# Layer 1's scan tables made in layer 0's merge and parked in DRAM, in a two-layer decoder step on eight cores

## The chip, the cores and the metric

The kernel runs on all 8 cores of one Trainium2 chip, one program on every core. Each core takes one of the eight prompt sequences (2048 positions) and 16 of the 128 sample sequences (8 positions each): 2176 columns of 1024 channels. The metric is the device time of the slowest core in microseconds (us).

## The reference, cut to what matters

Two layers of the same form. In each, `x @ w_in` feeds three branches (a state-space scan, a gated mix, a causal pooling) and three gates; the gated branches are summed and multiplied with `w_o` (the merge), added to x and normalised; a convolutional feed-forward network and a second norm follow. The change concerns the tables of the scan, which depend on weights alone:

```
dt = exp(log_step);  mag = exp(a_re * dt)
ab_re, ab_im = mag * cos(a_im * dt), mag * sin(a_im * dt)
k = ((ab - 1) / a)                     (complex)
bb = k * b                             (complex, [groups, states, channels])
h[t] = ab * h[t-1] + bb @ u[t];   y[t] = Re(c @ h[t]) + d * u[t]
...
merged = sum_i sigmoid(gate_i) * (y_i @ w_br_i)
x1 = LN(alpha*x + merged @ w_o);  x_out = LN(alpha*x1 + ConvFFN(x1))
```

The kernel runs the scan over blocks of 8 positions. For that it needs powers 0 to 8 of `ab` (`pr`, `pi_`), and two big tables of bf16: `CA` (c times ab to the powers 1 to 8) and `XT` (bb times ab to the powers 7 to 0), each [128, 2, 16, 16, 8].

## The kernel before, in words

Everything stays in SBUF as columns of `xb`; the engines' programs are written out by hand, each in its own order, with semaphores between them. For one layer, every engine runs its part of the branches (`pe_branches`, `act_branches`, `dve_branches`, `pool_branches`, `sp_branches`), then of the merge (`pe_merge` and so on), of the first norm, the feed-forward, and the second norm. Nothing reorders these queues.

The start of the branches, in the order of the queues:

- PE (TensorE): `first_up` (32 matmuls of 512 columns, tile 0 of the scan's input u), `UP(1)`, `KP` (taps of a short filter, from `CA`), `UP(2)`, `REORDER(0)` (u sorted into blocks), `XTR` (32 transposes that turn `XT` into `Xt`), then `X(0)`, the first of eight scan stages, `VP(0)`, `Y(0)` and so on. Its results outside the scan go to a ring of four PSUM banks: a bank is filled again only when the result that lay four places before has been read out.
- ACT (ScalarE): `table_angles` (exponents and sines), `taps_c` (small bf16 copies, which wait for VectorE's `bb`), `u_evict(0)`, `u_evict(1)` (copies out of the ring), `rotation(0)`, `u_evict(2)`, `uu_evict(0)`, `xt_evict` (eight copies of `Xt`), `rotation(1)`, `magu_fill`.
- DVE (VectorE): `angles`, `powers`, `kb_products` (small operations), then four `table_part`s of three operations on 2048 elements each for `CA` and `XT`, with `rot_angles`, `k_rows`, `rot_finish` between them, then the scan stage `S(0)`.
- Pool waits in layer 1 for `d_st` (the stores of the second norm's last units, which lie where later buffers go) and issues the loads of `w_g`, `wtm`, `w_p`.
- SP writes the filter taps `kz` to DRAM and reads them back as `traw`, which ScalarE turns into `Tt` (`t_order`) for `Y(n)`.

The merge has 40 steps, of a channel group and a column tile each: steps 4 to 39 follow the branches. A step has three products, each a gate (8 matmuls) and a branch (2 or 4), so a step on 512 columns has 34 matmuls and the one on the 128 sample columns the same 34, short ones. ScalarE takes a tanh of each gate, VectorE multiplies and adds (five operations a step). PE may be four products ahead: the gate of product g waits for tanh g-4, its branch for product g-4's multiplication (`th_done` and `mul_done`). Steps 6, 9, 14, 19, 24 are the short ones up to step 25.

In the second norm of layer 0, `sp_norm` stores the results unit by unit (`put`); after unit 11 it loads layer 1's parameters (`load_params`: `bc`, `h0t`, `bct`), when the last product has been made. Pool loads `w_first` for layer 1 at the same point.

## Time and profile before

| what | before |
|---|---|
| median of 3 runs | 2231.42 us (2227.93 to 2579.95) |
| profiled execution | 2229.36 us |
| its span on the slowest core (core 3) | 2227.8 us |
| spans of all cores | 2220.1 to 2227.8 us |
| granted TensorE clock, mean of each core | 0.954 to 0.960 |
| DMA: mean rate | 78 GB/s |

The profile is of one execution on core 3. Times in it are us from the start of the span; steps 4 to 39 of layer 0's merge are from 268 us to about 490 us, layer 1 begins at about 1111 us.

### The profile page before, as it was taken

The page shows a single profiled execution, that of the slowest core. Times are in us where ns is not written, and L with a number is a line of the kernel's source. Part 1 is how long each engine was busy: PE and PEld are TensorE (multiplying, and loading weights), DVE is VectorE, ACT ScalarE, POOL GpSimd, SP SyncE. Part 2 cuts the span into 40 slices and gives each one's busy share as a digit, 9 for nine tenths or more (in the row PEclk, how much of TensorE's full clock was granted, in tenths as well). Part 3 has the DMA queues.
Part 4 walks back from the last instruction along what each step waited for, and adds up shares of the span by engine and source line. Part 5 has one row for each costly group of instructions (what it writes and reads, how often), then busy time and mean ns, then how long its engine had stood idle before and what let it go on. Part 6 is the DMA issues. An engine that isn't in the chain of part 4 may idle for free.

```text
span 2227.8 us, 36386 instructions; the slowest of 8 cores (2220.1 to 2227.8 us)
## 1 busy us (share of the span) xinstructions
PE 2033.5 (91%) x12416; PEld 1000.1 (45%) x12416; DVE 1525.5 (68%) x2324; ACT 1006.6 (45%) x1629; POOL 176.6 (8%) x230
## 2 busy tenths in 40 slices
PE   5798999999699999899857989999997999998996
PEld 2454454444244444444524544444443444444444
DVE  7767454447899999724587765444477999995335
ACT  3645332337655555324446453332375555552335
POOL 3001000002200000001210010000022000000000
PEclk9898999999799999999978989999998999999998
DMA  9316263122244322104241271711322444211142
GB/s 163 71 39 139 64 126 60 40 82 89 97 80 77 67 41 44 60 29 152 80 110 43 51 169 21 152 36 38 105 86 81 84 76 72 43 33 60 38 142 86
DMA packets 108464, 173.95 MB, mean 78 GB/s; under 512 B 44510, under 2 KB 73406, under 8 KB 105436
## 3 DMA queue, kind: packets, MB, share of 16 engines
q0 software_dynamic: 20768, 70.46, 18.4%
q1 hardware_dynamic: 87516, 101.17, 14.3%
q8 instruction: 103, 1.69, 0.3%
q14 instruction: 77, 0.63, 0.1%
HBM read 192.45 MB, written 50.06 MB: 109 GB/s over the span
## 4 chain that ended last, share of the span: by engine, by line
PE 53%; DVE 20%; issue 17%; ACT 7%; DMA 1%; POOL 1%; DVEq 0%; ACTq 0%; POOLq 0%
PE ps L1354 16%; PE ps L2068 14%; DVE y L2030 8%; PE ps L1367 7%; PE ps L2051 4%; ACT y L1981 3%; PE ps L441 3%; DVE gb L1996 3%; PE ps L485 1%; DVE xh L1601 1%; PE ps L1724 1%; DMA xb<-xq 1%; DVE gbf L161 1%; PE ps L1490 1%; PE ps L472 1%
## 5 line engine op out<-in xcount | busy, mean ns | idle before, releaser
L1944 PE MATMUL ps<-xb,wup 128*128 128x512 bf16 x2816 | 625.8, 380 | 39.2 <-DVE y L2030 37.7
L1944 PEld LDWEIGHTS ps<-xb,wup 128*128 128x128 bf16 x2816 | 271.1, 98 | 373.8 <-issue 65.2
L2030 DVE SCALAR_TENSOR_TENSOR y<-ps,spm,y 128x1023 f32<-128x1023 f32 (+1 forms) x352 | 426.5, 1273 | 11.1 <-ACT y L1981 11.1
L2068 PE MATMUL ps<-gb,wdn 128*128 128x512 bf16 (+1 forms) x1760 | 328.3, 349 | 13.2 <-DVE y L2030 13.2
L1380 ACT ACTIVATE th<-ps,halfb 128x512 f32<-128x512 f32 (+1 forms) x240 | 149.6, 623 | 357.1 <-PE ps L1354 357.1
L1354 PE MATMUL ps<-xb,wm 128*128 128x512 bf16 (+1 forms) x1440 | 293.5, 347 | 0.0
L2068 PEld LDWEIGHTS ps<-gb,wdn 128*128 128x128 bf16 x1760 | 158.3, 98 | 182.6 <-issue 17.9
L1392 DVE SCALAR_TENSOR_TENSOR mA<-th,ps 128x512 f32<-128x512 f32 (+1 forms) x160 | 97.3, 608 | 176.4 <-PE ps L1367 167.9
L1981 ACT ACTIVATE y<-ps,spm 128x1024 f32<-128x1024 f32 x176 | 210.5, 1217 | 0.1
L1354 PEld LDWEIGHTS ps<-xb,wm 128*128 128x128 bf16 x1440 | 130.3, 98 | 135.9
L1956 ACT ACTIVATE y<-y 128x1024 f32<-128x1024 f32 x88 | 92.9, 1056 | 120.9 <-DVE y L2037 120.9
L2051 PE MATMUL ps<-mg,wo 128*128 128x512 bf16 (+1 forms) x640 | 119.3, 347 | 0.0
L1996 DVE TENSOR_TENSOR gb<-y,y 128x1024 bf16<-128x1024 f32 x88 | 107.9, 1226 | 9.5 <-DVE ys L2019 0.5
L1354 PE MATMUL ps<-xb,wf 128*128 128x512 bf16 (+1 forms) x480 | 102.0, 357 | 6.5 <-ACT sg L857 3.6
L1392 DVE SCALAR_TENSOR_TENSOR mB<-th,ps 128x512 f32<-128x512 f32 (+1 forms) x80 | 48.6, 607 | 71.3 <-ACT th L1380 62.7
L1807 DVE SCALAR_TENSOR_TENSOR xy<-xy,ps 128x512 f32<-128x512 f32 x32 | 21.6, 685 | 98.6 <-PE ps L2068 56.8
L2051 PEld LDWEIGHTS ps<-mg,wo 128*128 128x128 bf16 x640 | 57.5, 98 | 60.9
L1979 ACT COPY csp<-ps 128x2 f32<-128x2 f32 x88 | 14.1, 161 | 143.6 <-PE ps L1944 133.7
L441 PE MATMUL ps<-xb,w_first 128*128 128x512 bf16 (+1 forms) x256 | 54.5, 378 | 21.8 <-ACT ust L758 16.1
L485 PE MATMUL ps<-w_p,xb 128*128 128x512 bf16 x272 | 68.0, 408 | 3.9 <-DVE hso L1028 3.1
L1354 PEld LDWEIGHTS ps<-xb,wf 128*128 128x128 bf16 x480 | 44.2, 100 | 55.9 <-issue 13.4
L1897 POOL DMA_DIRECT2D wup<-w_up x38 | 20.1, 528 | 539.1 <-PE ps L1937 539.1
(322 smaller groups left out, 2565.8 us busy)
## 6 DMA issues: line engine op xcount, KB each, us to landing
wup<-w_up POOLq DMA_DIRECT2D x44, 512.0 KB, 5.2
wm<-w_m POOLq DMA_DIRECT2D x12, 1088.0 KB, 8.8
res<-xh SPq DMA_DIRECT2D x24, 512.0 KB, 2.6
wdn<-w_dn POOLq DMA_DIRECT2D x22, 512.0 KB, 7.4
xy<-res SPq DMA_DIRECT2D x20, 512.0 KB, 6.9
dz<-zst SPq DMA_DIRECT2D x16, 512.0 KB, 4.1
zf<-dz SPq DMA_DIRECT2D x16, 512.0 KB, 5.8
res<-xy SPq DMA_DIRECT2D x16, 512.0 KB, 2.7
```

The source lines that it names most:

```text
L441: i = pe.matmul(b[:, 0:n], w[:, k, j0:j0 + 128], xb[:, k, c0:c0 + n], start=k == 0, stop=k == KC - 1)
L1354: x = pe.matmul(bank(2 * loc % 8)[:, 0:n], w[:, 8 * br + k, :], xb[:, k, c0:c0 + n], start=k == 0, stop=k == KC - 1)
L1367: x = pe.matmul(bank((2 * loc + 1) % 8)[:, 0:n], w[:, koff + k, :], y, start=k == 0, stop=k == nk - 1)
L1380: A.ok(act.activation(th[g % 4][:, 0:n], bank(2 * loc % 8)[:, 0:n], AF.Tanh, bias=halfb[l][:, 8 + br * 8 + dc:9 + br * 8 + dc], scale=0.5) ...
L1392: V.ok(dve.scalar_tensor_tensor(b if i == 0 else a, th[g % 4][:, 0:n], 1.0, bank((6 * s + 2 * i + 1) % 8)[:, 0:n], ALU.add, ALU.mult), mul ...
L1944: x = pe.matmul(slot(nn)[:, 512 * hf:512 * hf + 512], w[:, k, j, :], xb[:, k, c0:c0 + 512], start=k == 0, stop=k == KC - 1)
L1956: A.ok(act.activation(g, g, AF.Gelu_apprx_tanh), gelu_done)
L1981: A.ok(act.activation(yv[set_of[(kind, p)]][j][:], slot(use + j)[:], AF.Identity, bias=sp_[:, SP_CB + ch:SP_CB + ch + 1], scale=taps(ch)[2 ...
L1996: V.ok(dve.tensor_tensor(gb[:, phys(p), c0:c0 + (128 if kind == "S" else 1024)], a, b, ALU.mult), mult_done)
L2030: tok[j] = V.ok(dve.scalar_tensor_tensor(y, slot(use + j)[:, 0:1024 - sh], taps(ch)[2 - sh], y, ALU.mult, ALU.add), tap_done if sh == 2 el ...
L2051: x = pe.matmul(pb, wo[:, k, dc * 128:(dc + 1) * 128], mg[:, k, c0:c0 + n], start=k == 0, stop=k == KC - 1)
L2068: x = pe.matmul(pb, wdn[:, k, dc * 128:(dc + 1) * 128], gb[:, phys(k), c0:c0 + n], start=k == 0, stop=k == NPAIR - 1)
```

## The change

- Layer 0 makes its own tables as before. Functions take a set of tiles (`Small`) so that the same code serves a second set, `next_set`, placed where the first norm's first buffers go later.
- In layer 0's merge: ScalarE does `table_exp` after step 4, `table_mag` after 5, `table_sin` after 6, `taps_c` after 9; VectorE does `angles` after step 5, `powers` after 7, `kb_products` after 8, and after each of steps 10 to 25 one `next_piece` (three operations on 512 elements, a quarter of a part of a table). SP loads `bc` of layer 1 first, and stores each piece, the small tables and the taps to DRAM tensors (`park`, `park_b`, `park_s`); VectorE's piece k waits until piece k-2 is stored. Only then SP goes on to the first norm's loads.
- In layer 0's second norm SP loads them back: after unit 11 `tables_back` (four small ones, `CA`, `bbz`, `cb0`) ahead of `h0t` and `bct`; after unit 12 it waits for the last statistics and loads `XT`. `bc` is no longer loaded there.
- In layer 1, PE does `XTR` directly after `UP(1)`, ahead of `KP`. ScalarE does `u_evict(0)`, waits for `d_st` and `xb_done`, and does `rotation(0)` ahead of `u_evict(1)`. VectorE does `rot_angles(0)`, waits for the same two, `rot_finish(0)`, `rot_angles(1)`, then the eight copies of `Xt` (ScalarE's before), then `k_rows`, then `S(0)`.
- Some semaphores are joined: `h0t` and `bct` share one, `wpl` is counted with the bands.

The core of the diff:

```
-        ring = u_banks(0) + u_banks(1) + [("k", 0, 0)] + u_banks(2) + uu_banks(0, 8)
-        ring += [("xt", u, 0) for u in range(8)]
+        xt_banks = [("xt", u, 0) for u in range(8)]
+        ring = u_banks(0) + u_banks(1) + (xt_banks if l else []) + [("k", 0, 0)] + u_banks(2) + uu_banks(0, 8)
+        ring += [] if l else xt_banks
...
+    def tables_back():
+        sp.dma_start(out=tn[:, 3], in_=park_s[:, 304:320]).then_inc(d_back["small"], 16)
+        sp.dma_start(out=pr[:].rearrange("p a b -> p (a b)"), in_=park_s[:, 0:144]).then_inc(d_back["small"], 16)
+        sp.dma_start(out=pi_[:].rearrange("p a b -> p (a b)"), in_=park_s[:, 144:288]).then_inc(d_back["small"], 16)
+        sp.dma_start(out=mag8[:], in_=park_s[:, 288:304]).then_inc(d_back["small"], 16)
+        sp.dma_start(out=CA[:].rearrange("p r a c t -> p (r a c t)"), in_=park[:, 0:2].rearrange("p k q x -> p (k q x)")).then_inc(d_back["CA"], 16)
+        sp.dma_start(out=bbz[:].rearrange("p r a c -> p (r a c)"), in_=park_b[:, 512:1536]).then_inc(d_back["CA"], 16)
+        sp.dma_start(out=cb0[:].rearrange("p r a c -> p (r a c)"), in_=park_b[:, 0:512]).then_inc(d_back["CA"], 16)
...
             first_up()
             UP(1)
+            if l:
+                XTR()
             KP()
             UP(2)
             REORDER(0)
-            XTR()
+            if l == 0:
+                XTR()
             X(0)
...
@@ act_branches
+                u_evict(0)
+                act.wait_ge(d_st, 128)
+                act.wait_ge(xb_done, 40)
+                rotation(0)
+            else:
+                table_exp(own_set)
+                table_mag(own_set)
+                table_sin(own_set)
+                taps_c(own_set)
+                u_evict(0)
             u_evict(1)
-            rotation(0)
+            if l == 0:
+                rotation(0)
             u_evict(2)
             uu_evict(0)
-            xt_evict()
+            if l == 0:
+                xt_evict()
             rotation(1)
...
+        def table_part(t, k, a0, na, out, w, s):
...
+            x, y = [q[:, a0:a0 + na].unsqueeze(3).to_broadcast([128, na, 16, 8]) for q in (x, y)]
+            u, v = [q[:, a0:a0 + na, rg].unsqueeze(2).to_broadcast([128, na, 16, 8]) for q in (u, v)]
+            vtt(w[0], x, u, ALU.mult)
+            V.ok(dve.tensor_tensor(w[1], y, v, ALU.mult))
+            V.own()
...
+        def next_piece(k):
+            if k > 1:
+                dve.wait_ge(d_made, 16 * (k - 1))
+            w = [v[:].rearrange("p (a c t) -> p a c t", a=4, c=16) for v in wt]
+            table_part(next_set, k // 4, 4 * (k % 4), 4, piece[k % 2][:], w, made)
...
@@ dve_branches
+                dve.wait_ge(d_back["small"], 64)
+                rot_angles(0)
+                dve.wait_ge(d_st, 128)
+                dve.wait_ge(xb_done, 40)
+                rot_finish(0)
...
             rot_angles(1)
-            need(dve, rsin_done, 2)
+            dve.wait_ge(rsin_done, 2 + 4 * l)
             V.own()
             V.ok(dve.memset(planes[:, :, :, 0:1], 0.0))
+            if l:
+                for u in range(8):
+                    filled(dve, "xt", u, 0)
+                    dve.tensor_copy(Xt[:, 2 * u:2 * u + 2].rearrange("p a r s -> p (a r s)"), rbank("xt", u, 0)).then_inc(xt_out, 1)
+                k_rows()
...
         def act_merge():
             for s in range(4, 40):
                 merge_tanhs(s)
+                if l == 0 and s == 4:
+                    need(act, ga_done, 17)
+                    table_exp(next_set)
+                if l == 0 and s == 5:
+                    table_mag(next_set)
+                if l == 0 and s == 6:
+                    table_sin(next_set)
+                if l == 0 and s == 9:
+                    taps_c(next_set)
 
         def dve_merge():
             for s in range(4, 40):
                 merge_sums(s)
+                if l == 0 and s == 5:
+                    angles(next_set)
+                if l == 0 and s == 7:
+                    powers(next_set)
+                if l == 0 and s == 8:
+                    kb_products(next_set)
+                if l == 0 and 9 < s < 26:
+                    next_piece(s - 10)
...
@@ first norm, SP
+                if l == 0:
+                    need(sp, ga_done, 17)
+                    sp.dma_start(out=next_set.bc[:], in_=bcin[1]).then_inc(d_bc, 16)
+                    need(sp, mag8_done, 1, 1)
...
+                    for k in range(16):
+                        sp.wait_ge(made, k + 1)
+                        if k:
+                            sp.wait_ge(d_made, 16 * k)
+                        sp.dma_start(out=park[:, k // 4, k % 4], in_=piece[k % 2][:].rearrange("p a c t -> p (a c t)")).then_inc(d_made, 16)
+                    sp.wait_ge(d_made, 256)
+                    sp.wait_ge(d_small, 48)
                 sp.wait_ge(br_full, 120 * l + 30)
...
@@ second norm, SP
                     if u == 11 and to_xb:
                         sp.wait_ge(prod_full, 40 * m + 40)
+                        tables_back()
                         load_params(l + 1)
+                    if u == 12 and to_xb:
+                        sp.wait_ge(stat_full, 10 * m + 10)
+                        sp.dma_start(out=XT[:].rearrange("p r a c t -> p (r a c t)"), in_=park[:, 2:4].rearrange("p k q x -> p (k q x)")).then_inc(
+                            d_back["XT"], 16)
```

## Rows read from the trace of the kernel before

**Rows 1.** The page's first part: busy us, share, instructions of PE.
```profile
PE 2033.5 (91%) x12416; PEld 1000.1 (45%) x12416; DVE 1525.5 (68%) x2324; ACT 1006.6 (45%) x1629; POOL 176.6 (8%) x230
```

**Rows 2.** Busy time by stretch; PEclk is the granted clock, then DMA share.
```profile
1121.00:1185.00 64.00, 34.66 (x288) 17.36 (x288) 51.90 (x63) 31.46 (x52) 7.28 (x13) 0.76 0.39 79
301.00:411.00 110.00, 110.00 (x596) 53.21 (x594) 53.85 (x90) 32.81 (x53) 3.69 (x7) 1.00 0.42 85
```

**Rows 3.** Timeline of PE, layer 1's start: start, duration, work, [idle before <-releaser].
```profile
1110.95 9.88 PE L453 MATMUL ps<-xb,w_first 128*128 128x512 bf16 x32 [2.54 <-DMA w_first<-w_in]
1136.95 8.83 PE L441 MATMUL ps<-xb,w_first 128*128 128x512 bf16 x32 [16.13 <-ACT ust L758]
...
1149.83 0.23 PE L616 MATMUL ps<-cb,bbz 128*32 128x16 bf16 x5 [4.04 <-DVE CA L984]
...
1161.14 3.51 PE L441 MATMUL ps<-xb,w_first 128*128 128x512 bf16 x8 [2.81 <-DVE kz L1009]
...
1172.34 4.01 PE L547 MATMUL ps<-ident,XT 128*128 128x128 bf16 x32 [0.79 <-ACT U L807]
1177.83 1.07 PE L571 MATMUL ps<-U,Xt 128*64 128x128 bf16 x16 [1.48 <-ACT Xt L791]
```

**Rows 4.** Timeline of DVE, layer 1's start.
```profile
1121.99 0.34 DVE L161 TENSOR_TENSOR tn<-spm,tn 128x16 f32<-128x16 f32 x1 [1.25 <-ACT tn L722]
...
1123.91 0.18 DVE L173 COPY tn<-yr 128x16 f32<-128x16 f32 x1
...
1132.50 0.43 DVE L161 TENSOR_TENSOR big<-tn,bc 128x256 f32<-128x256 f32 x1
...
1134.90 2.29 DVE L161 TENSOR_TENSOR big<-bc,pr 128x2048 f32<-128x2048 f32 x1
...
1149.79 1.23 DVE L161 TENSOR_TENSOR ry<-tn,iot 128x1024 f32<-128x1024 f32 x1
...
1160.37 0.62 DVE L1009 CAST kz<-ps 128x448 bf16<-128x448 f32 x1
...
1183.53 1.23 DVE L1051 TENSOR_TENSOR_SCAN tB<-magu,tA 128x512 f32<-128x512 f32 x1 [0.70 <-ACT magu L768]
```

**Rows 5.** Timeline of ACT, layer 1's start.
```profile
1120.84 0.88 ACT L1751 ACTIVATE gbf<-gbf,spm 128x128 f32<-128x128 f32 x2 [0.19 <-DVE gbf L161]
...
1134.94 1.26 ACT L737 CAST bbz<-bb 64x512 bf16<-64x512 f32 x2 [8.62 <-DVE bb L970]
1136.22 2.05 ACT L758 CAST ust<-ps 128x512 bf16<-128x512 f32 x4
...
1153.29 1.06 ACT L744 ACTIVATE rs<-ry 128x1024 f32<-128x1024 f32 x1 [6.82 <-DVE ry L161]
...
1173.52 4.06 ACT L791 CAST Xt<-ps 128x512 bf16<-128x512 f32 x8
1177.67 1.06 ACT L744 ACTIVATE rs_b<-ry_b 128x1024 f32<-128x1024 f32 x1
...
1183.96 1.28 ACT L777 ACT_TABLE_LOAD   x1
```

**Rows 6.** Busy time by stretch as in Rows 2, around the norm's end.
```profile
1118.00:1121.00 3.00, 2.82 (x14) 1.08 (x11) 2.36 (x4) 2.05 (x6) 2.10 (x4) 1.00 1.06 343
1123.00:1125.00 2.00, 0.00 (x0) 0.00 (x0) 1.38 (x8) 1.37 (x2) 0.00 (x0) 0.62 0.08 23
```

**Rows 7.** Timeline of POOL: the first load of layer 1.
```profile
1125.25 0.54 POOL L1182 DMA_DIRECT2D w_g<-w_in  x1 [2.94 <-DMA res_s<-gbf]
```

**Rows 8.** Timeline of PE in layer 0's merge: first gates of steps 8, 9, 10.
```profile
292.24 1.89 PE L1354 MATMUL ps<-xb,wf 128*128 128x512 bf16 x8
...
299.57 0.61 PE L1354 MATMUL ps<-xb,wf 128*128 128x128 bf16 x8
...
301.47 1.89 PE L1354 MATMUL ps<-xb,wm 128*128 128x512 bf16 x8
```

**Rows 9.** Timeline of DVE in layer 0's merge: the last sum of a full step.
```profile
300.77 0.69 DVE L169 SCALAR_TENSOR_TENSOR mg<-mA,mB 128x512 bf16<-128x512 f32 x1
```

More of the change, by code:

```diff
@@ L82, in own @@
             self.e.wait_ge(*self.newest)
-def tile_of(c0):
-    return min(c0 // 512, 4)
+Small = namedtuple("Small", "l tn xm yr mag s2 s3 q9 yi pr pi mag8 bb bc cb0 bbz e")
 def build_program():
```

277 lines of the change are left out of this document (153 added, 124 removed).

## The prediction

> **What bounds the kernel now.** I read the page's busy times first: TensorE works 91% of the span [rows 1], so a gain has to come from a place where it stands still. The table of busy time by stretch shows where: in the merge it is busy without a gap at full clock, VectorE at 49% beside it [rows 2]; in the 64 us after the second norm of layer 0 it is busy 34.66 us at a mean clock of 0.76, while VectorE has 51.90 us [rows 2]. The timeline of TensorE tells who holds it there: 16.13 us for ScalarE's copies of u, 4.04 us for CA, 2.81 us for the taps, and X(0) starts only at 1177.83 [rows 3]. Behind ScalarE stands VectorE: the copies of u queue behind bbz, which waited 8.62 us for bb [rows 5]. VectorE itself starts at 1121.99 and has no idle time until the transposes; twelve operations of about 2.29 us, a table part being three, are most of it [rows 4]. The first scan starts at 1183.53, held by magu from ScalarE [rows 4]. So layer 1's start hangs on VectorE's tables, and layer 0's merge on TensorE alone.
>
> **Removed in layer 1.** The small chain of VectorE lasted from 1121.99 to 1134.90, 12.9 us; the four parts are 12 x 2.29 = 27.5 us [rows 4]. ScalarE loses its share, and xt_evict of 4.06 us, which stood between the sorted u and rotation(1) [rows 5]. This doesn't come back one to one. I follow what is late next.
>
> **The new start of layer 1.** first_up ends at 1110.95 + 9.88 = 1120.8 [rows 3]; ScalarE leaves the norm at 1121.7 [rows 5]. u_evict(0) takes 2.05 us [rows 5], to 1124. Then both engines stop for d_st and the last copies into xb. The trace shows this time as the start of Pool's first load, which waited for the last store: D = 1125.25 [rows 7]. TensorE does UP(1) beside it, from 1122.7 to 1131.5 (8.83 us [rows 3]).
>
> From D: a table load of 1.28 us (a row of another load [rows 5]) and rotation(0). Its five operations take 5.2 us (from 1153.29 to 1158.44 before, as the first of them at 1.06 us says [rows 5]): D + 6.5. u_evict(1): D + 8.6. VectorE meanwhile: rot_finish(0) two operations, 2.0 us, which start after the third of the rotation, so they end at D + 6.5; rot_angles(1) 3.3 us (1149.79 to 1153.1 by its first operation of 1.23 and two more of 0.69 and 1.22 [rows 4]): D + 9.8. Then eight copies of Xt. The nearest row is the copy of 448 elements out of PSUM, 0.62 us [rows 4]; at a pitch of 0.61 us eight are 4.9 us: D + 14.8. XTR hides beneath them, four banks ahead. KP needs the fifth copy, takes 2 us (before 1149.83 to 1151.8 [rows 3]), and ends at D + 14.9; UP(2) follows, 6.9 us at full clock and 8.8 at half, I take 7.5: D + 22.4. k_rows (1 us) hides beneath UP(2). From the end of UP(2) (1161.14 + 3.51 = 1164.65 [rows 3]) to the start of xt_evict (1173.52 [rows 5]) were 8.9 us of copy, sort and copy, which stay: D + 31.3. There rotation(1) starts, before at 1177.67 [rows 5]; magu and the scan keep their distance of 5.9 us to it.
>
> With D unmoved, rotation(1) starts at 1156.6, a gain of 21.1 us. **D moves.** SP's queue gets CA (1.0 MB), XT (1.0), bbz and cb0 (0.4) and small ones, loses bc (0.5): about 2.0 MB more in front of the last stores, and XT goes in after unit 12, ahead of seven stores. The DMA engines have no room there: share 1.06 at 343 GB/s just ahead of the norm's end; they are idle again by 1123 to 1125, share 0.08 [rows 6]. 2.0 MB at 343 GB/s are 5.8 us. Up to 1.5 us of it fit into the gap between the last issue and D, so D moves by 4.3 to 5.8 us; the ends are 0 (the engines carry it beside the norm) and 8 us (the small transfers are slow, w_first is held up too). I take 4.5. The gain of layer 1 is 21.1 - 4.5 = 16.6 us, bounds 13 to 21. The parts behind the scan keep their order and distances: the read-back of the taps waits for the sorted u and moves with it; w_g and w_p are loaded from D on, long before VP(0).
>
> For transfers the Trainium skill (DMA: Bandwidth & Descriptors, "Two cost components") has a fit of 2.0 us plus bytes at 436 GB/s. By it, an estimate: 2.0 MB would move D by 4.6 us; the row's 343 GB/s is lower.
>
> **Added in layer 0's merge.** A full step lasts 299.57 - 292.24 = 7.33 us, a short one 1.90 [rows 8]. An operation of VectorE on 512 elements takes 0.69 us [rows 9]; a full step has five, with the gaps for its own results 3.9 us. A piece is three of them: 2.2 us, as the big ones are in proportion (2048 in 2.29 [rows 4], a quarter is 0.57 and the fixed part). Five steps are 4 x 7.33 + 1.9 = 31.2 us for TensorE; VectorE has 4 x 3.9 + 1.95 + 5 x 2.2 = 28.6. It fits, and TensorE may be four products ahead, so pieces cost nothing. The cover is thin: at 2.73 us per piece it is gone.
>
> The small chain is another matter. Powers took from 1123.91 to 1132.50, 8.6 us with its wait and one slow operation, about 6.4 us without; kb_products 2.4 us [rows 4]. Powers stands between step 7 and 8. Its last branch ends at 292.24, where step 8 begins [rows 8]; VectorE's three operations behind it, with tanh 21 a little late by two table loads, end step 7 at about 294.8, powers ends at 301.2, product 24's multiplication at 301.9. TensorE wants it for branch 28, in short step 9, at 300.6: 1.3 us idle. Then kb_products holds product 27 until 307.8, and branch 31 would start at 306.7: 1.1 us. Sum 2.4 us. On ScalarE: the exponents and sines are 0.3 us each, but function tables have to be exchanged; the trace has Sin, Gelu, Ln and Exp loads at 1.28 us and none between Gelu and tanh. If tanh is to be loaded again after the second exponent, tanh 18 is late and gate 22 stands 1.9 us, and all behind is 0.7 us worse: 5 us. Bounds 0 to 8; I take 3, nearer to the first, as there tanh needs one load back, behind the sines, and the trace shows functions that share one.
>
> [...] The Trainium skill (ScalarE: Activation LUTs, "What ACT_TABLE_LOAD costs") adds a drain of 1.38 us to each; in this trace the activation after the load at 1183.96 starts 1.29 us after it, without one [rows 5]. With the drain, an estimate, tanh 21 would be late by 2.8 us more and the merge's cost about 5 instead of 3.
>
> SP is moved as well: its loads for the first norm wait until piece 15 is stored, after step 25 instead of step 10. They are wanted after step 39, some 14 steps of 7.33 us later [rows 8]; hidden. Each store has a step's time to land; nothing else queues on SP there. The joined semaphores, Pool's clearing of bbz (1 us) and the new order of Pool cost nothing: nobody waits for them.
>
> **Sum.** -16.6 + 3 = -13.6 us. The profiled execution took 2229.36, so 2215.8; the median of the runs is 2 us above it. I predict 2217. The clock may add a little: TensorE's gaps at half clock are shorter.
>
> **Rivals.**
> 1. The wait for the stores takes the place of the wait for tables: if w_first and the stores share bandwidth so badly that D moves by 10 us, or the merge costs 9, the net is -11 + 3 or -16.6 + 9, about -8: 2223. For it: DMA share above 1 for 15 us. Against: DMA idle from 1123 on.
> 2. The transfers are hidden and the merge's stalls absorbed: -21 + 1, 2210. For it: CA goes in at 1103, before the norm's last stores, when the queues are nearly empty.
> 3. Slower: VectorE becomes the bound of steps 10 to 25. If a piece's operations with their broadcast operands cost what 1024 plain elements do (1.23 us [rows 4]), a piece is 3.8 us, VectorE has 17.6 + 19 = 36.6 us in five steps against 31.2; over 16 steps 17 us are lost, net about +3: 2234. It decides from 2.73 us per piece, and outweighs the gain from about 3.6. Against it: the 2048 ones ran at the plain pace.
>
> **Numbers.** Forecast (net -10 to -18) 0.62; rival 1 0.17; rival 2 0.12; rival 3 0.09. The range for 8 in 10 is 2209 to 2227: it takes the bounds of D and of the merge (-21 + 1, -13 + 8). 2% of the time, about what a measurement of this kernel can tell from no change, are 45 us; all cases lie within. Faster by more 0.01, within 0.97, slower by more 0.02.
>
> **What would show it.** Layer 1: w_g's load issued at about 1129 to 1131 less the shift of layer 0; TensorE's wait of 16 us ahead of UP(1) down to 2; X(0) some 39 us after ScalarE leaves the norm instead of 56 (1177.83 - 1121.7 [rows 3, 5]). Merge: two or three gaps of TensorE of 1 to 2 us between steps 6 and 10, none in 10 to 25, VectorE at about 90% there. I am wrong if the pieces open gaps in steps 10 to 25, if D moves by more than 8 us, or if something behind the first scan waits on a fixed time.

## The result, and the profile after

The changed kernel takes 2221.28 us (median of 8 runs), the kernel before, run beside it, 2230.94 us. The ratio is 0.9958, with a 95% interval of 0.9944 to 0.9973: 9.4 us gained, where 13.6 were forecast. The prediction was 2217 us, range 2209 to 2227. In some executions the cores of one die had a lower granted clock and took longer; the ratios leave these out, and the stretches below are of executions without them.

The profiled execution took 2220.86 us. The page's first part for it, to be read against [rows 1]: at this level the shares of the engines are nearly the same, and VectorE's instructions went from 2324 to 2368.

```profile
PE 2009.2 (91%) x12219; PEld 995.5 (45%) x12416; DVE 1534.8 (69%) x2368; ACT 1004.5 (45%) x1623; POOL 175.5 (8%) x230
```

So I cut every kernel's timelines at the same events and took the median over the eight cores, in us. "Norm's end" is the end of ScalarE's last row of layer 0's second norm; "last store" is the start of Pool's load of w_g, which waits for it. The feed-forward part ends with its last product; the 18.7 us from there to the norm's end are the same in both kernels and are not in the table.

| stretch | before | after | difference |
|---|---|---|---|
| start to the first gate of layer 0's merge behind the last GLU | 263.03 | 262.06 | -1.0 |
| merge, from that gate to the first output product | 220.66 | 222.19 | +1.5 |
| output product and first norm | 81.02 | 80.16 | -0.9 |
| feed-forward part of layer 0 | 532.71 | 534.56 | +1.9 |
| norm's end to last store | 3.26 | 10.35 | +7.1 |
| norm's end to the first scan (holds the row above) | 61.83 | 48.11 | -13.7 |
| first scan to the first output product of layer 1 | 411.93 | 412.36 | +0.4 |
| from there to the end | 632.94 | 635.34 | +2.4 |

The differences, that of the last store left out, add up to -9.4 us. Two rows are no finding: the first lasts 258 to 268 us from core to core, and the stretch behind the first scan 409 to 414. In all others the cores of the two kernels don't overlap. Layer 1's start won 13.7 us. Two stretches whose code is the same in both kernels, the feed-forward part and the end, lost 4.3 us of it. These I had not foreseen.

The timeline of TensorE in layer 1's start, after, core 6 (columns as in [rows 3]). The norm ends at 1121.10 here.

```profile
1120.18 1.89 PE L482 MATMUL ps<-xb,w_first 128*128 128x512 bf16 x8 [2.60 <-DMA w_first<-w_in]
1122.25 7.07 PE L470 MATMUL ps<-xb,w_first 128*128 128x512 bf16 x31 [0.17 <-ACT ust L798]
1139.40 2.05 PE L579 MATMUL ps<-ident,XT 128*128 128x128 bf16 x16 [10.09 <-ACT ust L798]
...
1148.09 6.85 PE L470 MATMUL ps<-xb,w_first 128*128 128x512 bf16 x31 [0.16 <-issue]
...
1165.44 0.64 PE L603 MATMUL ps<-U,Xt 128*64 128x128 bf16 x16 [2.23 <-ACT U L850]
```

The wait of 16.13 us [rows 3] is 0.17 us, X(0) starts 44.3 us after the norm's end instead of 56 (the forecast had 39). But there is a new wait of 10.09 us in front of the transposes, put down to ScalarE's second copies of u. The timelines of ScalarE, Pool and VectorE say what these wait for (against [rows 5], [rows 7] and [rows 4]):

```profile
1132.25 1.28 ACT L784 ACT_TABLE_LOAD   x1 [8.68 <-DMA res_s<-gbf]
...
1138.69 2.03 ACT L798 CAST ust<-ps 128x512 bf16<-128x512 f32 x4
...
1165.38 1.06 ACT L784 ACTIVATE rs_b<-ry_b 128x1024 f32<-128x1024 f32 x1
```

```profile
1132.61 0.54 POOL L1251 DMA_DIRECT2D w_g<-w_in  x1 [10.65 <-DMA res_s<-gbf]
```

```profile
1136.87 0.69 DVE L165 TENSOR_SCALAR rs<-rs 128x1024 f32<-128x1024 f32 x1 [13.03 <-ACT rs L787]
...
1142.55 4.88 DVE L1218 CAST Xt<-ps 128x512 bf16<-128x512 f32 x8
...
1171.24 1.22 DVE L1110 TENSOR_TENSOR_SCAN tB<-magu,tA 128x512 f32<-128x512 f32 x1 [1.23 <-ACT magu L811]
```

All three engines stand still for the last store of layer 0 (res_s from gbf). Pool's load behind it starts 11.5 us after the norm's end on this core; on core 3 of the kernel before it was 3.5 us [rows 5, 7].

Layer 0's merge in the timeline of TensorE, all its waits for VectorE, after, core 6:

```profile
297.06 0.38 PE L1436 MATMUL ps<-yc,wf 128*128 128x128 bf16 x4 [0.19 <-DVE mB L1461]
303.02 1.02 PE L1436 MATMUL ps<-yc,wm 128*128 128x512 bf16 x4 [0.90 <-DVE mB L1461]
397.56 1.02 PE L1436 MATMUL ps<-yc,wm 128*128 128x512 bf16 x4 [0.42 <-DVE mB L1461]
```

The first stands in step 9, the second near the start of step 10, the third in step 25. The table by stretch for steps 10 to 25 and the start of 26 (columns: PE, PEld, DVE, ACT, POOL, granted clock, DMA share, GB/s; against the second of [rows 2]): VectorE is busy 86.91 of 110 us, 79%, and TensorE 108.12.

```profile
301.00:411.00 110.00, 108.12 (x569) 51.95 (x577) 86.91 (x142) 33.92 (x54) 2.65 (x5) 1.00 0.43 84
```

### The profile page after: what moved, and what is told of

Same layout as the page of the kernel before. It is cut to its first block, busy times and chain, and to the rows that moved or that the text cites. A ratio compares the mean times of both kernels' runs of the same rounds, so it can differ in the third digit from the quotient of the medians.

```text
span 2219.3 us, 36327 instructions; the slowest of 8 cores (2206.8 to 2219.3 us)
## 1 busy us (share of the span) xinstructions
PE 2009.2 (91%) x12219; PEld 995.5 (45%) x12416; DVE 1534.8 (69%) x2368; ACT 1004.5 (45%) x1623; POOL 175.5 (8%) x230
## 3 DMA queue, kind: packets, MB, share of 16 engines
q1 hardware_dynamic: 91404, 106.48, 15.2%
## 4 chain that ended last, share of the span: by engine, by line
PE 51%; DVE 20%; issue 18%; ACT 7%; DMA 2%; POOL 1%; DVEq 0%; SPq 0%; ACTq 0%; another core or an unknown queue 0%; POOLq 0%
PE ps L1423 14%; PE ps L2177 14%; DVE y L2139 8%; PE ps L1436 6%; PE ps L2160 3%; ACT y L2090 3%; PE ps L470 3%; DVE gb L2105 2%; PE ps L514 1%; DVE xh L1705 1%; DMA xb<-xq 1%; PE ps L1833 1%; PE ps L1594 1%; DVE y L2146 1%; PE ps L501 1%
## 5 line engine op out<-in xcount | busy, mean ns | idle before, releaser
L2053 PE MATMUL ps<-xb,wup 128*128 128x512 bf16 x2748 | 620.3, 381 | 44.7 <-DVE y L2139 39.6
L2177 PE MATMUL ps<-gb,wdn 128*128 128x512 bf16 (+1 forms) x1730 | 328.0, 350 | 14.8 <-DVE y L2139 13.2
L514 PE MATMUL ps<-w_p,xb 128*128 128x512 bf16 x260 | 63.0, 397 | 5.8 <-DVE hso L1087 3.1
L161 DVE TENSOR_TENSOR mB<-mA,mB 128x512 f32<-128x512 f32 (+1 forms) x80 | 50.8, 635 | 10.1 <-DVE mA L1461 2.3
```

The source lines that it names most:

```text
L514: i = pe.matmul(b, xb[:, k, 128 * j:128 * j + 128], w_p[:, k], start=k == 0, stop=k == KC - 1)
L2053: x = pe.matmul(slot(nn)[:, 512 * hf:512 * hf + 512], w[:, k, j, :], xb[:, k, c0:c0 + 512], start=k == 0, stop=k == KC - 1)
L2177: x = pe.matmul(pb, wdn[:, k, dc * 128:(dc + 1) * 128], gb[:, phys(k), c0:c0 + n], start=k == 0, stop=k == NPAIR - 1)
```

## The experiments

Most kernels are the changed kernel with one edit; e9 and e14 join some of these, e12 is one half of the change, and e13 is the kernel before with an addition. The numbers are medians over eight cores as in the table.

| run | merge | feed-forward | last store | first scan | end | ratio to before (95%) |
|---|---|---|---|---|---|---|
| before | 220.66 | 532.71 | 3.26 | 61.83 | 632.94 | 1 |
| after | 222.19 | 534.56 | 10.35 | 48.11 | 635.34 | 0.9958 (0.9944 to 0.9973) |
| e1_xt_late | 222.19 | 534.80 | 9.83 | 47.63 | 634.75 | 0.9944 (0.9922 to 0.9965) |
| e2_all_late | 222.19 | 535.28 | 3.20 | 49.85 | 634.79 | 0.9958 (0.9940 to 0.9975) |
| e3_xtr_old | 222.19 | 534.79 | 10.61 | 46.18 | 635.44 | none |
| e4_evict_first | 222.18 | 534.58 | 11.35 | 37.24 | 635.16 | 0.9899 (0.9860 to 0.9937) |
| e5_double | 244.08 | 533.98 | 10.39 | 48.53 | 636.19 | none (one execution) |
| e10_ca_late | 222.19 | 535.18 | 8.47 | 46.80 | 635.49 | none (one execution) |
| e11_small_late | 222.19 | 534.56 | 9.38 | 47.54 | 635.73 | none (one execution) |
| e12_park_only | 222.20 | 535.02 | 3.39 | 62.33 | 635.30 | 1.0017 (1.0006 to 1.0028) |
| e6_chain_later | 220.66 | 534.98 | 11.74 | 49.74 | 635.44 | none (one execution) |
| e9_first_chain | 220.66 | 534.99 | 12.22 | 37.54 | 634.81 | 0.9907 (0.9889 to 0.9925) |
| e14_first_chain_ca | 220.66 | 535.05 | 9.48 | 38.11 | 634.62 | 0.9912 (0.9894 to 0.9929) |
| e13_padded | 220.66 | 533.69 | 3.93 | 62.88 | 633.50 | none (one execution) |

"Last store" differs between the cores of one run by up to 6 us (8.0 to 13.5 in the changed kernel), so a difference of 1 us in its medians is little evidence.

**XT behind the stores (e1_xt_late).**

```
-                    if u == 12 and to_xb:
+                    if u == 19 and to_xb:
                         sp.wait_ge(stat_full, 10 * m + 10)
                         sp.dma_start(out=XT[:]..., in_=park[:, 2:4]...)
```

> The load of XT alone is moved behind the last store of the second norm; all else is the changed kernel. Marks, medians of the eight cores: from ScalarE's last row of the norm to Pool's first load of layer 1 (call it D) 3.3 us before and 10.4 us changed; to the first scan 61.8 and 48.1 us. Theory (the stores wait for bytes in front of them): 1.0 MB less ahead of them, 2.5 to 3.5 us at the 290 to 400 GB/s that the trace of the changed kernel shows there; D 10.4 to about 7.4, first scan 48.1 to about 45, the time 3 us less, 2218. Rival (the small transfers or w_first hold the stores): D stays within 1 us and so does the time, 2221. Second rival (XT now comes too late): D falls, but TensorE waits for XT ahead of the transposes and the first scan stays at 48.

Measured: the last store moved by 0.5 us, from 10.35 to 9.83, and the first scan by as much. XT's megabyte, ahead of seven of the stores, is not what made them late. The ratio is 0.9944, 3 us under the changed kernel's, which is what the theory had for the time; but the intervals overlap, and the stretches show nothing of the way it named.

**Everything but the small transfers behind the stores (e2_all_late).**

```
                         tables_back()
-                        load_params(l + 1)
-                    if u == 12 and to_xb:
+                    if u == 19 and to_xb:
...
+                        big_back()
+                        load_params(l + 1)
```

Here tables_back loads tn, pr, pi and mag8 alone, and big_back CA, bbz and cb0.

> XT, CA, bbz, cb0 and the parameters h0t and bct are all loaded behind the last store; only the four small transfers stay ahead. Theory (bytes ahead of the stores): D falls from 10.4 to 3.3 to 4.5 us after ScalarE leaves the norm, as in the kernel before, SP's issues of the stores are short again, and since XT is wanted 7 us and CA 12 us after D, both are in time; first scan 48.1 to 41 to 42 us, the time 6 to 7 us less, 2214 to 2215. Rival (the bytes come back on the other side): w_g and w_p are loaded at the same time, XT lands after its transposes want it, the first scan gains 3 us or less, 2218.

Measured: the last store is back at 3.20 us, but the scan is at 49.85, 1.7 us later than in the changed kernel. The timeline of TensorE in this kernel, core 6, shows the same wait at a new place:

```profile
1141.76 0.24 PE L653 MATMUL ps<-cb,bbz 128*32 128x16 bf16 x5 [7.72 <-DMA cb<-park_b]
```

The transposes begin 10.0 us behind the norm's end instead of 17.2 (medians), and then the taps wait 7.72 us for cb0. Its list of transfers says why (name, size, time from issue to landing): behind the stores these loads share the queues with w_g and w_p.

```profile
CA<-park SPq DMA_DIRECT2D x1, 1024.0 KB, 13.6
...
cb<-park_b SPq DMA_DIRECT2D x1, 128.0 KB, 22.6
```

**CA alone, and the small ones alone, behind the stores (e10_ca_late, e11_small_late).**

```
e10:  u == 11: tables_back() without CA;    u == 19: the load of CA
e11:  u == 11: tables_back() with tn, CA, bbz, cb0;   u == 19: pr, pi, mag8
```

> Of the transfers for layer 1 only the 1.05 MB load of the table CA is issued behind the last stores of layer 0; the small ones, bbz, cb0 and XT stay where the changed kernel has them. In the changed kernel the last store lands 10.35 us after the norm, in the kernel before 3.26 us, with XT moved behind 9.8, with all but the small ones moved 3.2. If it is CA's bytes ahead of the stores, the last store now lands 4 to 6 us after the norm, and as the table lands 16 us after its issue instead, TensorE waits for it ahead of the taps; the first scan stays at 48 to 50 us after the norm. Rival: it is the count of transfers on SyncE's queue (seven more there, issues held for 1 to 3 us each), not bytes: then the last store stays at 9 to 10 us after the norm.

> Of the transfers for layer 1 the three small ones (pr, pi and mag8, rows of 576 and 64 bytes, 152 KB in all) are issued behind the last stores; CA, bbz, cb0 and XT stay. In the changed kernel they land 3 to 10 us after issue while the DMA engines show a full share at 113 to 153 GB/s. If short rows are what holds the queue, the last store lands 3 or more us sooner (7 us after the norm instead of 10.35), and the first scan comes as much sooner. Rival, which I hold likelier as the run with only the small ones left in front had its last store at 3.2: they cost nothing by themselves, the last store stays at 9.5 to 10.5, and the scan at 48.

Measured: 8.47 us with CA late, 9.38 with the small ones late, against 10.35. Neither theory of the first holds as written: CA's 1.05 MB are worth 1.9 us, not 4 to 6, and its count as one transfer doesn't explain them either. The small ones are worth 1.0 us at most, within the spread. Together with XT's 0.5 us that is 3.4 of the 7.1 us; the rest would be bbz, cb0 and the two parameter loads, or what all of them do together, and wasn't taken apart. In the changed kernel's own issues on SyncE's queue (start, duration; SPq) all nine loads stand ahead of the first store, and single issues take longer than the 0.43 us of the first ones, up to 1.33:

```profile
1104.27 0.43 SPq L240 DMA_DIRECT2D CA<-park  x1
1104.74 1.33 SPq L241 DMA_DIRECT2D bbz<-park_b  x1
...
1108.26 0.69 SPq L1765 DMA_DIRECT2D res<-gbf  x1
1109.04 0.77 SPq L1804 DMA_DIRECT2D XT<-park  x1
```

The issues are late only in part. Taken apart by time and not by transfer (medians over the cores), the last store's issue starts 0.1 us after the norm's end before and 2.3 in the changed kernel, and from there to its landing it takes 2.6 and 7.3 us. So 2.2 of the 7.1 us are a later issue, and 4.7 a longer way from issue to landing. With CA late (e10) the issue is back at 0.1 and the way still takes 7.4 us: the 1.9 us that it won are the issue's. With XT late (e1) they are 0.3 and 8.8.

The table by stretch of the changed kernel (same core and columns as above) shows how little got through at the start. The DMA engines have a share of about 1 but move 113 and 153 GB/s, where the row I had used for the price has 343 at the same share [rows 6]. In the kernel before, core 6, the stretches at the same distance from the norm's end (1100:1103 and 1103:1106) have 296 and 194 GB/s, at shares of 1.00 and 1.08.

```profile
1105.00:1108.00 3.00, 1.86 (x16) 1.62 (x16) 2.79 (x3) 3.00 (x7) 0.70 (x2) 0.62 0.95 113
1108.00:1111.00 3.00, 0.92 (x3) 0.50 (x5) 2.79 (x3) 1.21 (x3) 3.00 (x2) 0.50 1.01 153
```

**The transposes back in their old place (e3_xtr_old).**

```
             UP(1)
-            if l:
-                XTR()
             KP(); UP(2); REORDER(0)
-            if l == 0:
-                XTR()
+            XTR()
             X(0)
```

and ScalarE evicts them again, as in the kernel before.

> Undoes one part: in layer 1 the transposes stand behind the sorting again and ScalarE copies them out; the order of rotation and copies of u stays the changed one. By the prediction's own sum the transposes put 5 us of VectorE copies and 1 us of wait ahead of UP(2), and save 4.1 us of ScalarE behind the sorting: taps start at D + 7, UP(2) at D + 9, rotation(1) at D + 29.7 instead of D + 31.3; the first scan 1 to 2 us sooner, the time 1 to 2 us less. Rival (the move of the transposes is a gain of its own, the 4.1 us of ScalarE): first scan and time 4 us more, 2225.

Measured: the scan comes at 46.18 us after the norm's end, 1.9 us sooner than with the transposes moved. The run has no ratio and says nothing on the whole time; its stretches alone are used. Moving the transposes and giving them to VectorE was no gain in itself: VectorE's eight copies (4.88 us) and the taps behind them stand in front of UP(2), which needs neither. The timeline of TensorE there, core 6:

```profile
1142.64 7.02 PE L470 MATMUL ps<-xb,w_first 128*128 128x512 bf16 x31 [0.34 <-issue]
```

The last store lands at 1133.36 here, so UP(2) starts 9.3 us behind it, against 15.5 in the changed kernel (1148.09 - 1132.61). Of these 6.2 us ScalarE's eight copies behind the sorted u, 4.06 us as in [rows 5], take most back.

**What doesn't need the stores, ahead of the wait for them (e4_evict_first).**

```
 ScalarE:  u_evict(0)
+          u_evict(1)
           act.wait_ge(d_st, 128); act.wait_ge(xb_done, 40)
           rotation(0)
 VectorE:  rot_angles(0)
+          rot_angles(1)
+          (the eight copies of Xt)
           dve.wait_ge(d_st, 128); dve.wait_ge(xb_done, 40)
           rot_finish(0)
```

> ScalarE copies u_evict(1) ahead of the wait for the stores, VectorE does rot_angles(1) and the copies of the transposes ahead of it; loads as in the changed kernel. Theory (the chain of layer 1's start hangs on D because two copies and the eight copies of Xt stand behind that wait): it now hangs on UP(1), which ends about 10 us after ScalarE leaves the norm; rotation(1) 8 to 10 us sooner, first scan at 38 to 40 us instead of 48.1, the time 8 to 10 us less, 2211 to 2213, D unmoved at 10.4. Rival (something else behind the stores is needed as well, the cleared kz of Pool or the rotation itself): 3 us or less.

Measured: 2209.0 us, the first scan at 37.24 us, 10.9 sooner than in the changed kernel, though the last store is no sooner (11.35). The timeline of TensorE, core 6:

```profile
1121.00 7.07 PE L470 MATMUL ps<-xb,w_first 128*128 128x512 bf16 x31 [0.17 <-ACT ust L798]
1127.91 0.83 PE L579 MATMUL ps<-ident,XT 128*128 128x128 bf16 x12
...
1133.95 5.13 PE L470 MATMUL ps<-xb,w_first 128*128 128x512 bf16 x23 [0.16 <-issue]
```

The wait of 10.09 us ahead of the transposes is gone, and UP(2) starts 1.5 us after the last store has landed (1132.4) instead of 15.5 us. The start hung on the stores because of what was queued behind the wait on ScalarE and VectorE; of that, only the rotation and its last steps (rotation(0), rot_finish(0)) have to come after it. The cores of one run say the same. In the changed kernel the first scan comes 37.3 to 38.6 us behind the last store on every core, though that store lies anywhere from 8.0 to 13.5 us behind the norm. In e14, which has the same edit, the last store lies from 6.0 to 11.4 us behind the norm and the scan at 37.3 to 38.2 all the same.

**Each piece computed twice (e5_double).** The output is unchanged; the work of the pieces is doubled.

```
+            table_part(next_set, ..., piece[k % 2][:], w, None)
             table_part(next_set, ..., piece[k % 2][:], w, made)
```

> Every piece of the tables is computed twice in layer 0's merge, the second time over the first; nothing else changes. My theory is that the pieces are hidden because VectorE has room in steps 10 to 25: the prediction's count was 28.6 of 31.2 us per five steps with a piece of 2.2 us; the trace after has pieces of three operations of 0.7 us, so 4.2 to 4.4 us a step with two computations against 3.5 us of sums and 6.24 us of TensorE a step. Two computations make about 39 us of VectorE's work per five steps against 31.2, so the merge of layer 0 should become bound by VectorE and last some 25 us longer (stretch from its first step to the first output product 247 us instead of 222.2). Rival: VectorE has much more room than the count says (its busy share of the whole merge in the trace after is only 66%), because sums wait for tanhs and not the other way round; then the second computation costs 0 to 8 us. Third, the forecast's rival of a dearer piece, has been answered by the trace after and would make this more than 40 us.

Measured: the merge is 21.9 us longer (244.08 against 222.19), the expected 25 less a little, and the one execution took 2245.74 us. TensorE's waits in the merge, core 6 (in total, times, longest):

```profile
PE ps L1437 <- DVE mB L1462: 16.0, 11, 3.7
```

In the changed kernel there are three of them with 1.5 us. So the pieces are free because VectorE has room, and by the forecast's count of that room: 17.6 + 5 x 4.4 = 39.6 us against 31.2, 27 us over 16 steps.

**The additions three steps later (e6_chain_later).**

```
-                if l == 0 and s == 7:
+                if l == 0 and s == 10:
                     powers(next_set)
-                if l == 0 and s == 8:
+                if l == 0 and s == 11:
                     kb_products(next_set)
-                if l == 0 and 9 < s < 26:
+                if l == 0 and 12 < s < 29:
```

> Only the place of the additions in layer 0's merge is changed: powers after step 10 instead of 7, the products with B after step 11 instead of 8, ScalarE's copies after step 12 instead of 9, the pieces after steps 13 to 28 instead of 10 to 25. In the changed kernel the merge of layer 0 is 1.5 us longer than before (222.2 us against 220.7 from its first step to the first output product), and TensorE has a gap of 0.9 us behind the step that follows the products with B. My theory is that these 1.5 us are the prediction's merge term: VectorE's sums are late behind the 5.9 us of powers and 2.3 us of products at the branch changes, and in later steps of one branch they are not. Then the stretch goes back to 220.7 to 221.0. Rival: the additions cost the same wherever they stand (ScalarE's table loads and angles, which stay where they are), and the stretch stays at 222.2.

Measured: the merge is back at 220.66 us, exactly that of before. The merge's price is where powers and kb_products stand (the copies and pieces behind them moved along), not what they cost. But the time of the one execution is 2220.47 us, no less than the changed kernel's: the next stretch, output product and first norm, went from 80.16 back to 81.08 (the section on the hardware has the clock there), and the last store and with it the scan came 1.4 and 1.6 us later, which is within what these differ between cores.

**One half of the change alone: made and parked, not used (e12_park_only).** Layer 1 loads its parameters and computes its tables as before; layer 0's merge does all that the change added.

```
-                        tables_back()
                         load_params(l + 1)
 layer 1:  angles, powers, kb_products, the four table parts, xt_evict as before
```

> One half of the change alone: layer 0's merge makes and parks the tables as in the changed kernel, but layer 1 loads nothing back and computes its own, in the order of the kernel before. Layer 1's start should be that of before (first scan 61.8 us after the norm), the merge of layer 0 222.2 us against 220.7. Beyond that the changed kernels all show the feed-forward part of layer 0 1.9 us longer (534.6 against 532.7) and the part of layer 1 behind its merge 2.4 us longer, though nothing in their code changed. Theory one: that comes with the additions to the program in the merge (its length, its buffers and DRAM regions), whatever layer 1's start does: here 534.6 and 635.3 again and a time of about 2236. Theory two: it comes with layer 1's new start or its transfers: then 532.7 and 632.9, and a time of 2231 to 2233.

Measured: theory one. The start of layer 1 is that of before (last store 3.39, first scan 62.33), and the feed-forward part is 535.02, the end 635.30. The ratio is 1.0017 (1.0006 to 1.0028): making and parking the tables costs 3.8 us (1.3 to 6.2). The merge's 1.5 us are the smaller part of it; most comes in stretches with unchanged code.

**Eighty small instructions added to the kernel before (e13_padded).**

```
                 merge_sums(s)
+                if l == 0 and 9 < s < 26:
+                    for q in range(5):
+                        V.ok(dve.memset(pad[:, 5 * (s - 10) + q:...], 0.0))
```

> The kernel before, with nothing but 80 one-column memsets added on VectorE, five after each of steps 10 to 25 of layer 0's merge (all hidden; the kernel that only parks has 82 more VectorE instructions than before). In the traces VectorE pauses for 0.2 to 0.5 us between two of its own instructions at places that are the same on all eight cores and differ from program to program: 2 in the first half of layer 0's feed-forward part before, 5 after. Theory: these places go with the count of VectorE's instructions ahead of them, so they move here too, and the feed-forward part of layer 0 is no longer 532.7 us on all cores but elsewhere in 532.5 to 535. Rival: they come from the other additions (transfers, buffers, DRAM regions), and pauses and part are those of before.

Measured: merge 220.66 us, nothing lost there; feed-forward part 533.1 us on four cores (532.9 to 533.1) and 534.4 on the other four. VectorE's pauses are now at other instructions (below): two in the stretch that the theory spoke of, as before, and a third behind it. So their places go with the instructions ahead of them; that there are five after the change isn't explained by the count alone.

**The gains together (e9_first_chain, e14_first_chain_ca).** The first is e4_evict_first with e6_chain_later, the second has CA's load behind the stores as well.

> The two edits that gained, together: layer 1's evictions, second half's angles and the eight copies of the transposes ahead of the wait for layer 0's last stores (as in the run that gave 2209.0 us), and the additions to the merge three steps later (as in the run beside this one). If the merge gives back its 1.5 us and nothing else moves, the time is 2207.5 us and the first scan 37.2 us after the norm. Rival: the merge stays at 222.2 us, time 2209. The feed-forward parts keep the 534.5 and 635.2 us of the changed kernel in both.

> The kernel beside this one, with the load of CA issued behind layer 0's last stores, which alone took the last store from 10.35 to 8.5 us after the norm. If the first scan still hangs on the last store (the wait of rotation), it comes 2 us sooner, at 35.3 us, and the time is 2205.5 us. Rival: with XT's transposes now done 7.5 us after the norm, TensorE reaches the taps 9 us after it, before CA has landed (9.3 us after an issue close to the norm's end), waits there, and the time is that of the kernel beside it or 1 to 2 us more.

Measured: 2209.58 and 2210.87 us, ratios 0.9907 and 0.9912, against 0.9899 for e4_evict_first: three kernels that can't be told apart. In e9 the merge gave back its 1.5 us and the norm's stretch took 0.9 of them (81.03). In e14 the last store came 2.7 us sooner than in e9 and the scan didn't. The rival's time holds, and its wait is there in the timeline of TensorE on core 6: the taps wait for CA.

```profile
1135.30 0.23 PE L650 MATMUL ps<-cb,bbz 128*32 128x16 bf16 x5 [1.75 <-DMA CA<-park]
```

## Why the prediction was near, and which terms were off

The time lies 4.3 us above the forecast and within the range. The net of 9.4 us is a little less than the 10 to 18 to which the forecast gave its 0.62. The mechanism of each of its two terms was right; both sizes were off, in opposite directions, and a third group of changes was missing. That the errors of +2.9 us in layer 1, -1.5 in the merge and +2.8 in all other stretches add up to no more than 4.2 is in part luck.

**The chain from the last store (right but for one sort).** The sum put rotation(1) at D + 31.3 us and the scan 5.9 us behind it, 37.2. Measured, the scan comes 48.11 - 10.35 = 37.8 us behind the last store. Step by step on core 6, from 1132.61: rotation(0) and its table load end 6.2 us behind it (forecast 6.5), u_evict(1) 8.1 (8.6), the eight copies 14.8 (14.8), rotation(1) starts at 32.8 (31.3). The 1.5 us stand between UP(2) and rotation(1): copy, sort and copy took 10.4 us for 8.9. The second sort is the longer one, at a granted clock of 0.57 (1.00 for the first):

```profile
1155.77 1.91 PE L531 MATMUL ps<-ust,shuf 32*128 32x512 bf16 x32 [0.82 <-ACT ust L798]
1159.94 3.26 PE L531 MATMUL ps<-ust,shuf 32*128 32x512 bf16 x32 [2.26 <-ACT U L850]
```

Two readings of rows before were a little off and cost nothing. The 8.83 us of UP(1) is not the product at half clock, as its stretch had a mean clock of 0.80, and UP(2) took 6.85 us for the 7.5 assumed; and VectorE had two short waits, 0.8 and 0.2 us, where I read none.

**The move of the last store (the term that was mis-sized).** The forecast priced 2.0 MB at the 343 GB/s of [rows 6] and took 4.5 us; it was 7.1, inside the bounds of 0 to 8. In the 6 us from 1105 on the engines moved a third to a half of that rate at the same share. Of the causes that I had named, the bytes of XT (0.5 us) and the small transfers (1.0 us) are each too little, and so is CA alone (1.9). That the loads other than the four small ones do it together is shown, by e2 (back to 3.20); how they divide it stays open. About a third of it is the later issue, the rest the longer way from issue to landing (see e10 and e11). By the fit in the Trainium skill (DMA: Bandwidth & Descriptors, "Two cost components") the estimate was 4.6 us; the trace doesn't agree, and the 7.1 us measured here decide. The gain of layer 1's start was therefore 13.7 us and not 16.6. The deeper fault is that I took the wait for the stores as given: e4 and e14 show that with three groups of work moved ahead of it the scan no longer follows the store, and 10.9 us more are won.

**The merge (mechanism right, size 1.5 us and not 3).** TensorE has to wait for VectorE behind powers and kb_products, and then once more, 0.42 us in step 25: the pieces open next to no gap. The forecast had 1.3 us behind powers and 1.1 behind the products; the rows show 0.19 and 0.90. Powers took 5.9 us (290.36 to 296.22) for the 6.4 assumed. It began 2.0 us after the first gate of step 8 (288.36 on this core) where I had 2.6 (294.8 against 292.24 [rows 8]), as tanh 21 wasn't late. The 0.5 us less of powers and the 0.6 us sooner are the whole of the difference between 1.3 and 0.19. The timeline of VectorE, core 6:

```profile
290.36 0.17 DVE L173 COPY ntn<-nyr 128x16 f32<-128x16 f32 x1
...
296.22 0.69 DVE L1461 SCALAR_TENSOR_TENSOR mB<-th,ps 128x512 f32<-128x512 f32 x1
...
308.74 0.69 DVE L161 TENSOR_TENSOR nwt<-nbc,nps 128x512 f32<-128x512 f32 x1
...
310.14 0.69 DVE L1038 TENSOR_TENSOR piece<-nwt,nwt 128x512 bf16<-128x512 f32 x1
```

Nor was tanh late. The timeline of ScalarE has two table loads in the whole merge, and none between the sines and the tanh behind them:

```profile
283.00 1.28 ACT L765 ACT_TABLE_LOAD   x1
284.30 0.32 ACT L765 ACTIVATE ns<-nyr 128x144 f32<-128x144 f32 x1
284.52 0.31 ACT L766 ACTIVATE ns<-nyr 128x144 f32<-128x144 f32 x1
284.74 1.25 ACT L1449 ACTIVATE th<-ps,halfb 128x512 f32<-128x512 f32 x2
```

The other load is at 271.94, ahead of the exponent. The forecast had sines, then one load back for tanh; that load doesn't exist. Nor does one from the exponent to tanh: the exponent runs at 273.24 and the next tanh at 273.83. The Trainium skill (ScalarE: Activation LUTs, "Table sets: the hidden batching unit") has exp and tanh in one set, and on this pair the trace agrees. The drain of 1.38 us that the Trainium skill (ScalarE: Activation LUTs, "What ACT_TABLE_LOAD costs") adds to a load is not seen: the first sine starts 1.30 us after the load's start.

**The pieces (right).** A piece is three operations of 0.69 us, 2.2 us with their gaps, as forecast, and e5 shows both the cover and its size. VectorE's busy share in these steps is 79% and not about 90%, as I had counted the gaps between its operations as work; they bind it all the same, as e5 shows. Rival 3, the dearer piece, is answered by these rows.

**Nothing behind the first scan (near right).** Up to layer 1's output product +0.4 us.

**What was missing.** I had priced a stretch with unchanged code at nothing. The feed-forward part costs 1.9 us more, the end 2.4, the first norm 0.9 less, the first stretch 1.0 less. Without these, -13.7 + 1.5 + 0.4 = -11.8 us would have come out, against the -13.6 forecast. Rival 1 (2223 us, stores 10 us late or a merge of 9) comes nearer in time than the forecast, 1.7 us against 4.3, but not in mechanism: the stores moved 7 us, and the rest of the loss is elsewhere.

## What to carry to other kernels

When a chain starts at a wait, ask of each instruction queued behind the wait whether it needs what is waited for: here two engines held work behind stores that only one function's memory depended on, and freeing it won 10.9 us, nearly as much as the whole change of layer 1's start. Loads put ahead of a layer's last stores can cost more than their bytes at the rate of a later moment (7.1 us here for the 4.5 counted), and moving them behind the stores brings the wait back at the first user of the table, so the size of the transfer matters less than who is late next. A gain of a few us in one stretch has to be followed to the end of the kernel, as stretches with the same code moved here by -0.9 to +2.4 us.

## What the runs showed of the hardware

**VectorE pauses at places fixed by the program.** A full unit of the feed-forward part lasts 14.9 us; some last 15.2. In those VectorE stands still for 0.2 to 0.5 us between two of its own instructions, at the same instructions on all eight cores. What VectorE waited for from 590 to 905 us, most of the way through the units (in total, times, longest; its waits for ScalarE left out), core 5, first before, then after, then e13_padded:

```profile
...
DVE gb L1996 <- DVE ys L2019: 0.3, 1, 0.3
DVE ys L2019 <- issue: 0.2, 1, 0.2
```

```profile
...
DVE gb L2105 <- DVE y L2139: 0.5, 1, 0.5
DVE y L2146 <- issue: 0.3, 1, 0.3
DVE gb L2105 <- DVE y L2146: 0.3, 1, 0.3
DVE ys L2128 <- DVE ys L2128: 0.3, 1, 0.3
DVE ys L2122 <- DVE ys L2122: 0.2, 1, 0.2
```

```profile
...
DVE gb L2001 <- DVE y L2042: 0.3, 1, 0.3
DVE y L2035 <- issue: 0.2, 1, 0.2
```

0.5 us before, 1.6 after; as VectorE has hardly any other idle time there, TensorE's units are 0.9 us later by their end. Lists like that of after stand in e6, e9, e12 and e14 too.

```profile
916.98 54.87 PE L2177 MATMUL ps<-gb,wdn 128*128 128x512 bf16 x242 [6.62 <-DVE y L2139]
```

Before, the same block takes 53.86 us, from 918.97. The tables by stretch give the granted clock in its first five us: 0.50 (1.2 GHz) after, a mean of 0.70 before; in the next five it is 1.00 (2.4 GHz) in both. After, then before:

```profile
917.00:922.00 5.00, 5.00 (x12) 1.76 (x13) 3.80 (x13) 2.18 (x5) 0.00 (x0) 0.50 0.39 88
```

```profile
919.00:924.00 5.00, 5.00 (x17) 1.98 (x18) 3.79 (x13) 2.18 (x5) 0.00 (x0) 0.70 0.41 91
```

This is 1.0 us, on six of eight cores after and on none before; with the pauses' 0.9 it makes up the 1.9 us of the feed-forward part on these six (534.5 to 534.6 us). On the other two, cores 1 and 6, the block takes 54.02 and 53.89 us, and still the part is the longest, 535.18 and 535.02. There VectorE waits for ScalarE once more in the first unit, 1.48 and 1.33 us, where the six have no wait. Core 1, timeline of VectorE:

```profile
605.09 3.66 DVE L2139 SCALAR_TENSOR_TENSOR y<-ps,spm,y 128x1023 f32<-128x1023 f32 x3 [1.48 <-ACT y L2090]
```

Here too TensorE's clock differs: in the first and second five us behind its wait of 16.14 us it was 0.50 and 0.92 on core 1, and 0.73 and 1.00 on core 5. That the slower products are what ScalarE and then VectorE wait for is likely and not shown.

In e13_padded the block shows both lengths in one program, and the cores' feed-forward parts fall into the two groups of 533.1 and 534.4 us (cores 1 and 5):

```profile
919.56 55.25 PE L2073 MATMUL ps<-gb,wdn 128*128 128x512 bf16 x242 [6.88 <-DVE y L2035]
```

```profile
920.87 53.70 PE L2073 MATMUL ps<-gb,wdn 128*128 128x512 bf16 x242 [6.87 <-DVE y L2035]
```

The same at the first norm: in the ten us with its wait of 4.95 us the mean clock was 0.83 after (on five of eight cores, 0.66 on the others), 0.66 before and 0.66 in e6 (core 5), and the stretch takes 80.16, 81.02 and 81.08 us. That takes back 0.9 of the merge's 1.5 us that e6 had won.

The 2.4 us of layer 1's end have the same parts (medians over the cores): its units take 0.6 us more up to the last wait, 355.55 and 356.19 us; the block behind that wait 1.4 us more, 53.96 and 55.31, longer on all eight cores; and what follows the last product 0.4 us more. The block in layer 1, core 5, before and after; at its start the clock was 0.69 and 0.50:

```profile
2024.84 53.89 PE L2068 MATMUL ps<-gb,wdn 128*128 128x512 bf16 x242 [6.62 <-DVE y L2030]
```

```profile
2011.82 55.29 PE L2177 MATMUL ps<-gb,wdn 128*128 128x512 bf16 x242 [6.62 <-DVE y L2139]
```

**A small load can take long.** The list of transfers of the changed kernel, core 6, has 8 KB in rows of 64 bytes (mag8) that landed 9.8 us after their issue, behind two loads of 72 KB with 3.7 and 7.8 us; in e2 they took 7.9.
